# A two-layer trunk (SSD scan, then window attention) on eight cores: three turns of data by transposing DMAs instead of TensorE

**Trace summary.** One profiled execution on the slowest core, in us unless ns is written; L12 is line 12 of the kernel. 1 busy time (PEld: TensorE's weight loads), 2 busy tenths in 40 slices (PEclk: granted clock), 3 DMA queues, 4 the chain that ended last, 5 costly groups with the idle time before them and its releaser, 6 DMA issues.

```text
span 4093.7 us, 76408 instructions; the slowest of 8 cores (4081.1 to 4093.7 us)
## 1 busy us (share of the span) xinstructions
PE 3786.6 (92%) x23600; PEld 1931.8 (47%) x23600; DVE 2264.7 (55%) x4376; ACT 1823.8 (45%) x4442; POOL 608.7 (15%) x956
## 2 busy tenths in 40 slices
...
GB/s 201 183 199 195 194 247 259 174 247 215 165 284 208 141 282 203 138 294 195 141 319 163 160 298 176 302 213 244 237 286 195 291 207 247 252 207 295 179 255 216
DMA packets 262166, 911.64 MB, mean 223 GB/s; under 512 B 33072, under 2 KB 43440, under 8 KB 261744
## 3 DMA queue, kind: packets, MB, share of 16 engines
...
## 4 chain that ended last, share of the span: by engine, by line
PE 76%; DMA 9%; DVE 6%; issue 4%; ACT 2%; POOL 1%; SPq 0%; DVEq 0%; ACTq 0%; POOLq 0%
PE ps L401 31%; PE ps L423 24%; PE ps L473 5%; PE ps L485 5%; DMA sb_wA<-wbf 2%; DMA sb_wB<-wbf 2%; DMA sb_hbuf<-h 2%; PE ps L514 1%; PE ps L387 1%; DMA sb_hbuf<-x 1%; PE ps L498 1%; PE ps L539 1%; PE ps L604 1%; DVE sb_hbuf L1052 1%; PE ps L570 1%
## 5 line engine op out<-in xcount | busy, mean ns | idle before, releaser
L423 PE MATMUL ps<-sb_wB,sb_aT 128*128 128x512 bf16 x4096 | 951.2, 384 | 41.8 <-DVE sb_hbuf L1052 16.6
L401 PE MATMUL ps<-sb_uTB,sb_wB 128*128 128x512 bf16 x4096 | 960.7, 386 | 24.1 <-DVE sb_hbuf L1052 23.6
L401 PE MATMUL ps<-sb_uTA,sb_wA 128*128 128x512 bf16 x2688 | 635.1, 387 | 25.5 <-DVE sb_hbuf L1052 15.5
L423 PEld LDWEIGHTS ps<-sb_wB,sb_aT 128*128 128x128 bf16 x4096 | 391.5, 99 | 507.1 <-issue 87.6
L401 PEld LDWEIGHTS ps<-sb_uTB,sb_wB 128*128 128x128 bf16 x4096 | 389.9, 99 | 474.0 <-issue 72.8
L1351 DVE TENSOR_TENSOR sb_aT<-sb_rl,ps 128x512 bf16<-128x512 bf16 x512 | 342.8, 684 | 285.6 <-ACT sb_rl L980 284.4
L1045 DVE SCALAR_TENSOR_TENSOR ps<-ps,sb_rsp,sb_wpost 128x512 f32<-128x512 f32 x256 | 180.8, 752 | 539.1 <-POOL sb_rsp L1398 538.8
L401 PEld LDWEIGHTS ps<-sb_uTA,sb_wA 128*128 128x128 bf16 x2688 | 259.7, 99 | 337.5 <-issue 68.1
L980 ACT ACTIVATE sb_rl<-ps 128x512 bf16<-128x512 f32 x512 | 298.5, 600 | 242.9 <-PE ps L401 191.1
L896 ACT ACTIVATE arena<-ps,sb_negm 128x128 bf16<-128x128 f32 x512 | 181.3, 366 | 456.9 <-DVE sb_esk L1240 449.1
L423 PE MATMUL ps<-sb_wA,arena 128*128 128x512 bf16 x1536 | 355.1, 383 | 14.5 <-DMA sb_wA<-wstream 5.4
...
## 6 DMA issues: line engine op xcount, KB each, us to landing
...
sb_hbuf<-h SPq DMA_DIRECT2D x128, 512.0 KB, 7.9
...
```

What stands on the lines that cost most here:

```text
L401: m = e.matmul(bk, w3[:, f, j * 128:(j + 1) * 128], uT[:, f, :], start=(f == 0), stop=(f == 7))
L423: m = e.matmul(bk[c, half], src[:, f, c * 128:(c + 1) * 128], w3[:, kk, half * 512:(half + 1) * 512], start=(f == 0 and not extra), stop=( ...
```

**Old kernel.**

| what | value |
|---|---|
| time, median of 3 runs | 4099.9 us (4092.16 to 4594.94) |
| the profiled execution: time / span | 4095.74 us / 4093.7 us |
| cores, first to last instruction | 4081.1 to 4093.7 us |
| granted TensorE clock, mean of a core | 0.971 to 0.974 |
| TensorE matmul busy | 3786.6 us, 92% |
| VectorE / ScalarE / GpSimd busy | 2264.7 (55%) / 1823.8 (45%) / 608.7 us (15%) |
| share of the chain that ended last | TensorE 76%, DMA 9%, VectorE 6%, issue 4%, ScalarE 2% |
| DMA | 911.64 MB, 223 GB/s |
| a 512 KB weight load, issue to landing, median | 5.1 us (wB), 5.6 us (wA) |

**Reference program.**

```python
# ssd_mixer: z, x, B, C and dt come from one projection; x, B, C go through a width-4 convolution and silu
cum = cumsum(dt * a)                                    # per chunk of 128
decay = exp(where(causal, cum[t] - cum[s], -inf))
y_intra = einsum("btgn,bsgn->btsg", C, B) * decay * dt @ x
y_inter = (C @ state) * exp(cum)
state = state * exp(cum_last) + (B * dt * exp(cum_last - cum))^T @ x
y = (y_intra + y_inter + D * x) * silu(z)
y = y * rsqrt(mean(y*y over its group of 256) + eps) * norm_w
mix = y @ w_out
# attention: 16 query heads, 4 kv heads of 64, sinks; out = softmax(q k^T) v, then @ w_o + b_o
# both layers: h = h + rms(mix); h = h + rms(square(relu(rms(h) @ w_up)) @ w_down)
```

**Modification.** x and B of a group go from `xcB` to `xbt` by three transposing DMAs of 128x512 (bf16), y goes from `yg` to `ynT` by four of 128x256, and the heads go from `ao` to `aoT` by four of 128x1024 to a tile, all issued by SyncE. The scaling of y by the norm weight, which ScalarE did on the way out of PSUM, is done in place by VectorE, one group later. The decay operands have one copy over all 128 partitions (rows from 46 on are zero) instead of two of 46, so the load of a group's cumulated decay waits for the products of the group before. RUNS is another table with the same numbers of slots. Buffers are the same.

```diff
@@ TensorE, ssd_a and ssd_b
-                    job = ("tr", t, g, p)
-                    bk = ps.take(E, "A", job, (xb_dve if p else xb_act, (t, g, p))).bitcast(BF16)
-                    E.wait_ge(xc_set, (t, g, 2))
-                    for cc in range(2):
-                        c = 2 * p + cc
-                        for j in range(3):
-                            m = e.transpose(bk[:, cc * 384 + j * 128:cc * 384 + (j + 1) * 128],
-                                            xcB[:, j, c * 128:(c + 1) * 128], ident_b)
-                    pe.inc(m, job)
                     yield
...
-                    m = e.matmul(bk, lhsG[p0:p0 + KR, j * 128:(j + 1) * 128], rhsG[p0:p0 + KR, j * T:(j + 1) * T],
-                                 start=True, stop=True)
+                    m = e.matmul(bk, lhsG[:, j * 128:(j + 1) * 128], rhsG[:, j * T:(j + 1) * T], start=True, stop=True)
...
+                    E.wait_ge(mt_set, (t, g, 3))
                     for cc in range(2):
                         c = 2 * p + cc
                         for j in range(4):
-                            E.wait_ge(mt_set, (t, g, j))
...
-                bk = ps.take(E, "A", ("yt", t, g), (yt_set, (t, g, 1))).bitcast(BF16)
-                for jj in range(2):
-                    for c in range(NCH):
-                        E.wait_ge(yn_set, (t, g, c))
-                        m = e.transpose(bk[:, jj * 512 + c * 128:jj * 512 + (c + 1) * 128],
-                                        yg[:, c, jj * 128:(jj + 1) * 128], ident_b)
-                pe.inc(m, ("yt", t, g))
@@ TensorE, attention (heads_out is gone from TensorE and ScalarE)
-                for f in range(8):
-                    m = e.transpose(bk[:, f * 128:(f + 1) * 128], ao[c % 2][:, f * 128:(f + 1) * 128], ident_b)
@@ ScalarE
+                    if j == 0 and (g or t):
+                        E.wait_ge(xb_in, (t, g - 1) if g else (t - 1, 7))
...
-                        xb_act.inc(e.activation(xbt[:, 0:2, :], tb[:, 0:768].rearrange("p (c f) -> p c f", c=2), AF.Copy),
-                                   (t, g, p))
...
-                    yt_set.inc(e.activation(ynT[:, 2 * g + jj, :], tb[:, jj * 512:(jj + 1) * 512], AF.Identity,
-                                            scale=pcols[:, col:col + 1]), (t, g, jj))
@@ VectorE (yt_scale runs in ssd_b of the next group, for group 7 in the output projection)
-                        xb_dve.inc(e.tensor_copy(xbt[:, 2:4, :], tb[:, 0:768].rearrange("p (c f) -> p c f", c=2)), (t, g, p))
+            def yt_scale(t, g):
+                E.wait_ge(yt_in, (t, g))
+                for jj in range(2):
+                    col = PC_SNW + 2 * g + jj
+                    yt_set.inc(e.tensor_scalar(ynT[:, 2 * g + jj, :], ynT[:, 2 * g + jj, :], pcols[:, col:col + 1], None, ALU.mult),
+                               (t, g, jj))
@@ SyncE, ssd_a
-                if g >= 2 or t:
-                    E.wait_ge(pe, ("R", t, g - 2, 3) if g >= 2 else ("R", t - 1, g + 6, 3))
+                if g or t:
+                    E.wait_ge(pe, ("R", t, g - 1, 3) if g else ("R", t - 1, 7, 3))
...
                     E.wait_ge(pe, ("ya", t, g - 1, 1) if g else ("ya", t - 1, 7, 1))
+                    E.wait_ge(xdt_set, (t, g - 1, 1) if g else (t - 1, 7, 1))
+                for j in range(3):
+                    E.wait_ge(xc_set, (t, g, j))
+                    xb_in.inc(e.dma_start(out=xbt[:, :, j * 128:(j + 1) * 128], in_=xcB[:, j, :], transpose=True), (t, g), 16)
@@ SyncE, ssd_b
+                E.wait_ge(yn_set, (t, g, 3))
+                if g == 0 and t:
+                    E.wait_ge(pe, ("o", "A", t - 1, 1))
+                for c in range(NCH):
+                    yt_in.inc(e.dma_start(out=ynT[:, 2 * g:2 * g + 2, c * 128:(c + 1) * 128], in_=yg[:, c, :], transpose=True),
+                              (t, g), 16)
@@ SyncE, attention
+            def heads_out(k, c):
+                E.wait_ge(ao_set, (k, 4 * c + 3))
+                if k > NT:
+                    E.wait_ge(pe, ("o", "A", k - 1, 1))
+                at_in[c % 2].inc(e.dma_start(out=aoT[:, :, c * 128:(c + 1) * 128], in_=ao[c % 2], transpose=True), (k, c), 16)
@@ GpSimd, ssd_a
-                    E.wait_ge(xb_dve if p else xb_act, (t, g, p))
+                    E.wait_ge(xb_in, (t, g))
```

More of the change, by code:

```diff
@@ L21 @@
 NA, NB = 5, 5
-KR = 46
 FIRST = {"A": 0, "B": 150}
 RUNS = (
[L28 to L61, removed]
@@ new lines @@
+    "PPPPPPPXPXPPXXXXXXXXXXXXXXXXPXXXYYYXXYXXYXXYYPYYXXXXXXYXYXXYYYXYYYXYXYXXXXXYYXYXXXXXXYXXXYYXXYXYXYXYYYXXXXXXXYXXYXYYXY"
+    "XYYXXXXXYYXYXYXXXYXXYXXXYXYXYXYXXYYXYXYXYXXXXXYYXXXXXXXXYXXYYYYYYXXYYXXXXYXYXXXXXXYXXYYYXYYYXXYYYPXPXPYXPXXXXXXXYXYYXY"
+    "YYYYXYYPYYYYYYYYYYYYPYXXXYXYYYYYYYYYYYPXYXXYXXXXBXXXYXXYYYBBXYYYXXYXXYYXXYXXXXXBXXXYXXYBYYXYBYXXYPYBXYXXXXYXXXYXBXXXYX"
+    "XYYBYXYBYXXXYPBYXXYXXYXYXXBBXXXXYXXYBYYBYYBXYXXYXXYXYXYXXXXXBBXXXYBYBYYBXBYBYXYYXYXYXXXYXXXXXXBXXXXYBYBYYBBXYXYXBBXXXX"
@@ new lines @@
+    "YBYYBXXXYXXXBYXXXBXYYXYYYBXYXYXXYXPXYYXXPXYBXPBXXPXBYXBXXYYYXYXYYYYXYPYYYYYYYYYBYYYPXYBYBXXXXXXXXXXXXXXYYYYYYYYBBYBYBX"
+    "BYXXYYXYXYBYBYYYYXXYBYXPXXXYXXYXXBXBXXXBXBXXYXYYBYYYBYXPYXYXXXYYXBXBXXXXXXPXXXYBXYYBYXYYYXXBYYXXXBXXXYYXYXBYBYBYXXYYYX"
+    "YXYXYXYXXXXXXBXBXXXYBYBYYBXYYXXYXYBXXXBXYBYXYXXXXBXBXXXXXYXYYBBYXBYXBXYYXYXYXYXXXXBXXBXXYYXXYBYYXBYXYXBYXXPXYBYYYPXBXX"
+    "BXPBXBXPXBXBYXYBYBYBYXBYYYYYPBYBYYYYYYBBYYYBBBYBBBBYXXBPBYBXXXXYXXXXXBYYYYYYYBYBYBBYBYBXBXBYXBXBYYXBYBYYPXBYYYXXXBBBXY"
@@ new lines @@
+    "PYXBXXXYYXBXXXXBXXXXYXYYXXBXYPXBYYXYXYXYXXXYXYBXXXXYXBYBYYYXYXYXXYYXXXXXYXXYXBXXXXYXXYBYYXXBXYXYYYYXXXYXXBXXBXXXYXXYXY"
+    "BYXBYYYXXXXYYXXYXXXXBXBXBYXXYXXBXXYBXBBBYYBBYBYBYXXYYBXYYXXYXXXBXXXXYXXYBYYBXYBYXXXXYBPXPXBYXXPBXYBYPXBXBXXYYBBBYYYBBY"
+    "BYYBBYYYPBBYYBYYYYBYBYBBBYBBYBBYYBXBYBBBXBBBBBYBXXPBYYYYBYBYYBYBBBYBBBBXXYXXXBYXYXBXXXBXBXXYXBPYBXBBYBYBYYPBBYXXYBXYXY"
+    "XXXYXBXXBXXBBYXBXXXYXXYYYBYXYYXBYXXPYYXXXYXXXXBXBXXBXYXYYBXYYBYYXXXYXXYXXXXXXBYXXXYXXXYXYYBBXYBXYXYXYYXYXYYXXXXXBXBXXY"
@@ new lines @@
+    "XYYBYBXYXYYXXXYXXXYXYXXXXBYXXXXYXYXYYBBYXYXYBYXXYXBXYXXXXBYXBXXXXYXYXYYYBBYXXXXYBPPYYXBXBXXXBYXBXBPPYXXBYBXYYBYBYYYBYY"
+    "BYXYPBYYYYYYYYBBBBYXYYPBXBXBYXXXXXYXXXXBXBXYBBYYYBYBYYBYBYBYBBBYXXXXYBYBYBYBYBXXBYBYBYYYBBBYBXYXXXXBXYXXXBBBXPXBXXXXYX"
+    "YYBXYBXYXYYPYXYXXXXYXYXBXXXXXXYXYYBXYYBBXXYYPYXYXXYXXXXXBYXBXXYXYYBYXBXYYYXYYYXXXXXXYXXXXBXXXYXXYYYYBYBYXXYYXXXXXXXYXY"
+    "XBXXXXYXXYBYYXYBYBYXXYBXXXXYXXYXXBXBYXXXYXXYBYYYXBXXXYBYXXPBPBXBYPBXXYXBXXBYBXBYPXYYBBBYYBYYYBYYYXXPYBYYYYYYYYBYBYBBXB"
@@ new lines @@
+    "YPBXYXBXBYXXXXXBXXXBXXBBYYYYBYYBYYYBYBBYBBXBPXXYXYYYBBBYBXBXBYYPYBBBYBYBYBYXXXBXXYXBBBXXXBXBXXBXYXYYBYXBXYYYPXXYXYXYXX"
+    "XXXXXBYXXXYXXYYYBYXXYBXYYXYXXXYYXXXXBXXXXYXXYBYYBXXYBXYYXYYXXXXYXYXXXBXBXXYYBYYBYXBXYYXXXYYXXYXXXXXXXBYXXXYXXYBYYBYXYX"
+    "BXYXYXXYXXYXXYXXBXXXYXYXYYBBYYYXXYYYXXXXXYXXXXBXXYBBXBYYBBYYBBYYPPBBBBPYBPBYYYBYYYYYYYYBYBBYBYBXXBYYBPBYYYBYBYYYYBBBYB"
+    "BYBBBYXPXBYXXBXXXYXBXBXXBXXXXBBPXYXXBBYBYYBYBPXYYBBXYXXXXXBBYBBXYXXXXXYBBXXYXXYYYBYXYXBXYPYYYXXXXYXXXXXBXXXYXXYYYXYBYX"
@@ new lines @@
+    "XXXYXYXYYXXXXBXYXBXXYXXYBYYBXXBYXYXXYXYYXYXYXXXBXBXXXYXXYBYYXBYXBYXXXYXYXXXXXBYXBXXXYYYXXYBYYXBXYXBYXXYBXYXXXXYXBXBYXX"
+    "XYYXXYBYBYXBXYYYBXYXBBYXPXXYBXXXXXXYBBXYYBBYYYBYBYYBBYBYYBBBPBBPBPBYYBYYYBYYBYBBYBYYBBBBYBYYYYYYYYYBYYBYXPXBBBXXXBXXXX"
+    "XBXXXXBBXYXXXBXBYXXBXXXBBBBXBXXBBXBXXBXBXBXXBBXBXXBBBXBXXBBXPBBPBBXBXBPBPXBBXBBXPXBBBBXXXBBBXBXBXBXBXBXBBXBXBXBBXBXXXP"
+    "XXXBXXYBBYYBBYYBBBYBXXXYYXYYYYYBYBYYBXXXPBBYXXPBXBXXBBYXBXXBBXBXBXXBXXXBXXXXBPXBBXPXPBBXBBBXXBXPXXBXBBBBBXBBXPBXXXXBBB"
@@ new lines @@
+    "BBXXXBXXBBBXBBBXBXXBBXXXBBXXBXBXXBXXXXXXBXXXYYYYYBBXBXYBXBXYXXBXBXBXXBXXYXYXXXYBYYBYBYBBBBYBXBBYXXBPBYBXXXBBXYBXXXBPBB"
+    "BPBBXXBBXXBPBBBXBBPBBBBXPXBBBXBXXBBBXBXXBXBBXBBXXBBBBXXXBBBXBXBXBBBBXXPBXBXBXXBXBXXXBXXXBBBYYYYBBBYYBBXXBYBYXXBXXYXXBY"
+    "BYBYBYBYYBYBBXXXXXBXPBYXBXXXBBXBPXBXBBXXBXBYBXPBXXBXXBBXBXBBBXXXBBBXBXXBBBXBXXBBBXBXXBXBBXBXXBBBXBXXBBBXPBBPBBBBXXPBBB"
+    "XXBXPXBXBXXBBXBXXBXXBXBBBBBBXXXXBYYBYBBYBYBYBYBXXXYXYXXYYYYBYBYBBYBXXBXBXBBXBXXYXBBYBXXXBXXBPXBBBBXXXBBXBXXBBXXBXXBBXB"
@@ new lines @@
+    "XXBBXBXXBBBBXXXBBPBXBXBXXBBPBXBPBBBBBXXPBBBXBXBXBBXPXBXBBXXXBBXBXXXBXXXPBBBXXYBYBYYBBYYBBBYBXXXYXYXXYYYYBYYYBBBXXXXXXB"
+    "BXYXXBXBXXYBXBXXXBBXBXPXBXXXBXBBBXBXXBBXBXXBBXBXXBBBXBXXBBXPBBXBBXXBBBBXXXBBBXBXXBBPBBXBBXPPBBBXBBPBBBBXXBBBXBXBXPBXXB"
+    "BXXBXXXXXBBYYYYBBYBYBBYXXXYXXYXYYYYBBYBBYYBXBXXBXBBXBXXXBYBYBXXXPBXXBXBBBBXXXBBXBXXBXBXBXXBBBXBXXBBXBXXBBXBXXBXBBXBXXB"
+    "BPBBXBBXXBBBBXXXBBBXPBXBXXBXBXXBBPXBXXBPBPXBBXXBPBBXXBYYBBBYYYBBYBBXYXXYXXYXYYYYBBYYBBBXXYXXBXXBBBXBXXYBXBYBXXXBXXXBBB"
@@ L62 @@
+    "BBXXXBBBXBBXXBXBBXBXXBBBXBXXBBBXBXXBBBXBXXBBBXBXBXXBBBBXXXBBBXXBBXBXXBXXBBXXBXBBXXXBXXXBBBYYYBBBYYBBBBYBBBYYBBBYBYYYYY"
+    "BYBBBYBBBYBYBBBBBBBBBBBBBBBBBBBBBBBBBBBBBBBBBBBBBBBBBBBBBBBBBBBBBBBBBBBBBBBBBBBBBBBBBBBBBB"
 )
@@ L326, in build @@
         z_set, xr_act, xr_dve = count("z_set"), count("xr_act"), count("xr_dve")
-        xc_set, xb_act, xb_dve = count("xc_set"), count("xb_act"), count("xb_dve")
```

(81 more changed lines are left out.)

12 lines of the change are left out of this document (6 added, 6 removed).

**Outcome.** New time over old: 1.0163, so slower.

The changed kernel took 4167.87 us (median of 5 runs; the lowest 4159.22) beside 4100.29 us for the kernel before, a ratio of 1.0163 with an interval of 1.0147 to 1.0179: it is 68 us, or 1.6%, slower.

What follows compares the result with a forecast made beforehand. The prediction took TensorE to bound the kernel: 4100 us, less 86 for transposes, plus 24 for first-tile waits and 30 for waits in other groups and attention, gives 4068 us, range 3990 to 4330.

Steps and rivals of the forecast that it cites:

- TensorE bounds the kernel: Whole kernel: TensorE is 92% busy, without gaps in a settled stretch of the scan; only the first tile differs.
- 1536 transposes at 56 ns: On TensorE: 768 + 512 + 256 transposes removed, each occupying 56 ns in the settled stretch, 86 us together.
- these 86 us come off the path: On TensorE: the removed transposes' 86 us shorten the kernel; nothing is counted for ScalarE and VectorE.
- x and B by DMA cost mainly latency: In the scan: a turn takes about 5 us, like a weight load, and mostly hides in a group of about 30 us.
- the price of the waits: First tile: eight groups losing about 3 us, 24 us; other 56 groups and attention: 0.5 us a group, about 30 us.
- the sum: Whole kernel: 4100 - 86 + 24 + 30 = 4068 us.
- the first tile's term: First tile, short of weights and other work: eight groups losing about 3 us each make 24 us.
- The way to the other side: Every group: transposing transfers hold DMA engines or SyncE's queue, weights late, 3.5 us lost; about 4260 us; over 2% slower: 0.35.

**Why the prediction was wrong.**

The main cause of the outcome: turning the data by DMAs in SyncE's queue puts waits of about 154 us into the kernel, where it takes about 86 us off TensorE. About 68 us of them are due to transposing: a transposing DMA holds SyncE for 1.2 us or more at issue (681 us for 480), and SyncE issues, in one fixed order, 1150 of the 1264 loads of weights and every turn. Plain copies of the same bytes in the same places, each 0.61 us to issue, took 0.9998 of the time before; the transposing ones 1.0163; and plain copies with SyncE held longer by small extra DMAs 1.0311. The other 86 us or so came with plain copies too. The forecast was 4068 us, slightly faster; the kernel took 4168, slightly slower.

- **That TensorE bounds the kernel, and 1536 transposes at 56 ns are 86 us of its work.** Right in size. In the traces with all records the matmuls are busy 87 us less when the turns are plain copies, and 72 us less in the changed kernel, whose granted clock is also lower (0.959 against 0.971 in the two profiled cores). None of it is seen in the time, since waits took its place.
- **That these 86 us come off the path.** This holds only while nothing else in a group grows to fill them. In the third tile TensorE was full before (297.92 of 300 us between 700 and 1000 us) and at 275 of 300 us after.
- **That x and B by DMA cost mainly latency, about 5 us, hidden in a 30 us group.** The landing was right at the median (4.5 us for x and B). It was not hidden in the first tiles: from the silu that makes x and B to GpSimd's first multiplication of them it took 14.7 us in the first and 15.5 in the third, against 6.0 and 6.5 before, and TensorE's state products waited 64.3 us for it in all, against 1.7.
- **The step that failed: the price of the waits, 24 us for the first tile and 0.5 us for each other group, 54 us in all.** The measured cost is 68 + 86 = 154 us by the same reckoning, nearly three times that; TensorE's idle time grew by 119 us in the mean of the cores whose traces are whole. In the first tile these waits grew by 33 us, not far from the 24. But they grew by 20 us in the second and 20 in the third tile, which I had taken as settled, and by 8 us in each of the five after them, nearly what the transposes gave (9); the sum had 4 for each of these tiles (8 groups at 0.5). The sum priced the turns as latency and had no term for what their issue takes from SyncE: seven at 1.2 us and more are nine to ten microseconds of each group. With plain copies, which take half of that, the cost was still 86 us, so the 54 were too few even without transposing; only the first tile's term was near its case (27 us of waits with plain copies).
- **The way to the other side** was that a transposing transfer holds the DMA engines or SyncE's queue for several microseconds, 3.5 us lost in each group, and 4260 us. It named this mechanism. Holding SyncE, with nothing transposed, was enough to bring the waits; 3.5 us in each group was too much (154 / 64 = 2.4 us as an upper bound), and at 1.6% the loss stayed well below the 4260.
- **Which turn matters** was left open, and the trace of the change suggests x and B alone, since the largest new wait is theirs. The turns taken one by one, both with the old table, say otherwise: with only x and B by DMA the ratio was 1.0215, with only y and the heads 1.0241, and there x and B were on time. There the output projection waited 54 us for the turned heads, and VectorE 88 us for the turned y, with the state sums behind it. In the changed kernel, with its own table, these two are 16 and 19 us.
- **The table** of the fixed order was not priced. Without its adaptation the change costs 4.3% instead of 1.6%. The decay operands, which the sum left as they were, bring 0.3% by themselves.

The Trainium skill says, in "DMA: Bandwidth & Descriptors", section "Issuing engines are not separate DMA queues", that issuing from several engines saves only the time on the sequencer to start a DMA, "which is usually small relative to the DMA itself". For the weight loads here the trace agrees (0.32 us against 5.1 us to land before the change). For transposing DMAs it doesn't: 1.2 us against 3.4 to 4.5, seven times in a group, and together with the waits that plain copies bring too it decided the outcome.

What stays open: by which of its victims (late weights, late turns, late loads of the scan's small operands) SyncE's delay costs most, since all grow together; how the 86 us divide in the kernel with plain copies, between the issues, the waits ahead of them in SyncE's order, and the landing. SyncE's issues are there still 421 us above before (at the 0.23 to 0.29 us of kernel time that each microsecond of SyncE cost in the two steps from plain copies on, that would be 97 to 122 us, an estimate that is enough for the missing gain, but across a change of table). Turns that land late behind write-backs of weights, up to 28 us after issue with the old table, are a rival for a part of it that no run separates. Open is also how much the new table would bring with the turns on TensorE, and whether issuing the turns from ScalarE would help. Neither was tried.
